# Own-token stage of a hybrid decoder block: two slots of 128 tokens taken together

## What was changed

The stage's loop goes over 8 pairs of slots (NP). The tokens of both slots lie in one tile hTB of [128, 8, 2, 160], 32 halo and 128 own columns for each slot. The gated linear unit's products take 320 columns for each weight block, with no product for the halo alone; convolution, gates, output projection and the float32 sums take 256. q and qi stay at 512 columns for each slot. The halves of the linear unit lie in a bank each (ua, ub; ub first). PE's order becomes: two token transposes of the next pair, wi, q and qi of slot 0, linear unit blocks 0 and 1, q and qi of slot 1, blocks 2 and 3, transposes of slot 0's q and qi, taps of channels 0 and 1, transposes of slot 1's, taps of channels 2 and 3, the third token transpose, four gate groups, the sums, four gate groups, the output projection. ACT and DVE follow that order, with pre of the pair after next between the evictions of the two slots' transposes. Tokens of pair 0 are loaded ahead of SP's other loads, ACT does their pre ahead of the rope tables' sines, and DVE their reciprocal and hT ahead of the tables. Dg is built in pair 0 after the linear unit, with one signal for each channel block. gT, csb, csq, mean, rstd, snT, mcs and sgas have one buffer where they had two, each twice as large; nrm is done in place in csb, its subtraction ahead of the wait for the square root. SP's load of the pair after next stands at the head of its pair, ahead of the stores; POOL's wait for a2_pc counts 16 as before, now two for each pair.

The core of the diff (the lines it takes out stand in the code above):

```diff
+            NP = NS // 2
...
+            xh = sb("xhB", [64, D], F32, s2)
+            ss3 = sb("ss3", [128, 3], F32, s2)
+            rs3 = sb("rs3", [128, 3], F32, s2)
+            hTB = two("hTB", [128, 8, 2, 160], BF16)
...
+            sgl = two("sgl", [128, 320], F32)
+            wabs = sb("wabs", [128, 16], F32, s2)
+            gT = sb("gT", [128, 4, 2, 160], BF16, s2)
+            csb = sb("csb", [128, 4, 256], F32, s2)
+            csq = sb("csq", [128, 4, 256], F32, s2)
...
+            snT = sb("snT", [128, 4, 256], BF16, s2)
...
+            USES = ([("w", "a2_wi", 1, 1), ("q0", "a2_ropeq_in", 2, 1), ("qi0", "a2_ropeqi_in", 2, 1)] +
+                    [("u%d%s" % (c, h), sem, 4, c + 1) for c in (0, 1) for h, sem in (("a", "a2_gT"), ("b", "a2_sgl"))] +
+                    [("q1", "a2_ropeq_in", 2, 2), ("qi1", "a2_ropeqi_in", 2, 2)] +
+                    [("u%d%s" % (c, h), sem, 4, c + 1) for c in (2, 3) for h, sem in (("a", "a2_gT"), ("b", "a2_sgl"))] +
+                    [("tq0", "a2_qTs", 2, 1), ("tqi0", "a2_qiTs", 2, 1), ("c0", "a2_csb", 2, 1),
+                     ("tq1", "a2_qTs", 2, 2), ("tqi1", "a2_qiTs", 2, 2), ("c1", "a2_csb", 2, 2)] +
+                    [("g%d" % g, "a2_gate", 8, g + 1) for g in range(4)] + [("st", "a2_var", 1, 1)] +
+                    [("g%d" % g, "a2_gate", 8, g + 1) for g in range(4, 8)] +
+                    [("y%d" % y, "a2_mc", 4, y + 1) for y in range(4)])
...
+                sp.dma_start(out=xh[:], in_=x_halo[0:64, :]).then_inc(sg("a2_xh"), 16)
+                for k in range(2):
+                    sp.dma_start(out=xt2[k][:], in_=x_own[k * 128:(k + 1) * 128, :]).then_inc(sg("a2_x%d" % k), 16)
...
+                def load(i):
+                    qsp.wait_ge(sg("a2_hb"), 3 * i)
+                    sp.dma_start(out=xh[:], in_=x_halo[i * 64:(i + 1) * 64, :]).then_inc(sg("a2_xh"), 16)
+                    for k in range(2):
+                        j = 2 * i + k
+                        sp.dma_start(out=xt2[k][:], in_=x_own[j * 128:(j + 1) * 128, :]).then_inc(sg("a2_x%d" % k), 16)
...
+                for i in range(NP):
+                    if i + 2 < NP:
+                        load(i + 2)
+                    for k in range(2):
...
+                    qsp.wait_ge(sg("a2_gate"), 8 * i + 8)
+                    for k in range(2):
+                        sp.dma_start(out=sga_d[2 * i + k], in_=sgas[:, k, :, :].rearrange("p a b -> p (a b)")).then_inc(sg("a2_stga"), 16)
+                    qsp.wait_ge(sg("a2_mc"), 4 * i + 4)
+                    for k in range(2):
+                        sp.dma_start(out=mc_d[2 * i + k], in_=mcs[:, k, :, :].rearrange("p a b -> p (a b)")).then_inc(sg("a2_stmc"), 16)
...
+                qpool.wait_ge(sg("a2_pc"), 2 * NP)
...
+                def transposes(i, k):
+                    qpe.wait_ge(sg("a2_hT"), (3 * i, 3 * i - 1, 3 * i + 1)[k])
+                    qpe.wait_ge(sg("a2_hb"), 3 * i + k + 1)
+                    transpose8_pe(bank[k % 2], hb4[(3 * i + k) % 4], (64, 128, 128)[k]).then_inc(sg("a2_t"), 1)
+                for k in range(3):
+                    transposes(0, k)
+                for i in range(NP):
...
+                    def glu(c):
+                        for h, col0 in (("b", WU + 512 + c * 128), ("a", WU + c * 128)):
+                            a2_bank_free(i, "u%d%s" % (c, h))
+                            for kc in range(8):
+                                ins = pe.matmul(a2_bank(i, "u%d%s" % (c, h))[:, 0:320], wB[:, kc, col0:col0 + 128],
+                                                hT[:, kc, :, :].rearrange("p a b -> p (a b)"), start=(kc == 0), stop=(kc == 7))
+                            ins.then_inc(sg("a2_pu"), 1)
+                    def taps(b):
+                        a2_bank_free(i, "c%d" % b)
+                        for c in (2 * b, 2 * b + 1):
+                            qpe.wait_ge(sg("a2_Dg"), c + 1)
+                            qpe.wait_ge(sg("a2_gT"), 4 * i + c + 1)
+                            for jj in range(31):
+                                ins = pe.matmul(a2_bank(i, "c%d" % b)[:, (c % 2) * 256:(c % 2) * 256 + 256], Dg[:, c * 31 + jj, :],
+                                                gT[:, c, :, 2 + jj:2 + jj + 128], start=(jj == 0), stop=(jj == 30))
+                        ins.then_inc(sg("a2_pc"), 1)
...
+                    def gate(g):
+                        a2_bank_free(i, "g%d" % g)
...
+                            col0 = WGC + (2 * g + m) * 128
+                            for kc in range(8):
+                                ins = pe.matmul(a2_bank(i, "g%d" % g)[:, m * 256:(m + 1) * 256], wB[:, kc, col0:col0 + 128],
+                                                hT[:, kc, :, 32:160], start=(kc == 0), stop=(kc == 7))
...
+                    if i + 1 < NP:
+                        transposes(i + 1, 0)
+                        transposes(i + 1, 1)
+                    qpe.wait_ge(sg("a2_hT"), 3 * i + 3)
...
+                    for k in range(2):
+                        for kc in range(8):
+                            ins = pe.matmul(a2_bank(i, "w")[:, 8 * k:8 * k + 8], hT[:, kc, k, 32:160], wB[:, kc, WWI:WWI + 8],
+                                            start=(kc == 0), stop=(kc == 7))
+                    ins.then_inc(sg("a2_pw"), 1)
+                    query(0)
...
+                    glu(0)
+                    glu(1)
+                    query(1)
+                    glu(2)
+                    glu(3)
+                    turned(0)
+                    taps(0)
+                    turned(1)
+                    taps(1)
+                    if i + 1 < NP:
+                        transposes(i + 1, 2)
...
+                        gate(g)
...
+                    for g in range(4, 8):
+                        gate(g)
+                    qpe.wait_ge(sg("a2_snT"), i + 1)
+                    for y in range(4):
...
+                def pre(i):
+                    rows = ((xh, 64, "a2_xh"), (xt2[0], 128, "a2_x0"), (xt2[1], 128, "a2_x1"))
+                    qact.wait_ge(sg("a2_hb"), 3 * i)
+                    for k, (xt, n, ld) in enumerate(rows):
+                        qact.wait_ge(sg(ld), 16 * (i + 1))
+                        if 3 * i + k >= 4:
+                            qact.wait_ge(sg("a2_t"), 3 * i + k - 3)
+                        ach.step(act.activation(hb4[(3 * i + k) % 4][0:n, :], xt[0:n, :], AF.Square, accum_out=ss3[0:n, k:k + 1]))
+                    ach.settle()
+                    act.activation(rs3[:], ss3[:], AF.Sqrt, bias=EPS, scale=1.0 / D).then_inc(sg("a2_rms"), 1)
+                    qact.wait_ge(sg("a2_rrms"), i + 1)
+                    for k, (xt, n, ld) in enumerate(rows):
+                        act.activation(hb4[(3 * i + k) % 4][0:n, :], xt[0:n, :], AF.Copy, scale=rs3[0:n, k:k + 1]).then_inc(sg("a2_hb"), 1)
...
+                qact.wait_ge(sg("a2_ss1"), 1)
+                pre(0)
...
+                    turned(i, 0)
+                    if i + 2 < NP:
+                        pre(i + 2)
+                    turned(i, 1)
+                    qact.wait_ge(sg("a2_csb"), 2 * i + 2)
+                    act.activation(csq[:], csb[:], AF.Square).then_inc(sg("a2_csq"), 1)
+                    gates(i, range(4))
+                    qact.wait_ge(sg("a2_pst"), i + 1)
+                    act.activation(mean[:], a2_bank(i, "st")[:, 0:256], AF.Copy, scale=1.0 / 512).then_inc(sg("a2_mean"), 1)
...
+                    gates(i, range(4, 8))
...
+                recip(0)
+                for k in range(3):
+                    hT_of(0, k)
...
+                    if i + 1 < NP:
+                        hT_of(i + 1, 0)
+                        hT_of(i + 1, 1)
+                    ropes(0)
+                    glu(0)
+                    glu(1)
+                    ropes(1)
+                    glu(2)
+                    glu(3)
+                    if i + 2 < NP:
+                        recip(i + 2)
+                    if i == 0:
+                        qdve.wait_ge(sg("a2_ld_conv"), 64)
+                        for c in range(4):
+                            for jj in range(31):
+                                ins = dve.tensor_scalar(Dg[:, c * 31 + jj, :], identf[:], wdw[:, c, jj:jj + 1], None, ALU.mult)
...
+                    for b in range(2):
...
+                    if i + 1 < NP:
+                        hT_of(i + 1, 2)
...
+                    qdve.wait_ge(sg("a2_csq"), i + 1)
+                    dch.step(dve.tensor_tensor(csb[:], csb[:], mean[:].unsqueeze(1).to_broadcast([128, 4, 256]), ALU.subtract))
+                    qdve.wait_ge(sg("a2_std"), i + 1)
...
```

More of the change, by code:

```diff
@@ L291, in build_nc @@
             qiTs2 = two("qiTs", [128, 512], BF16)
[L292 to L301, removed]
@@ L371, in a2_pe @@
                 qpe.wait_ge(sg("ld_ident"), 16)
[L373 to L387, removed]
-                    qpe.wait_ge(sg("a2_ld_wq"), 16 * 24)
[L389 to L401, removed]
```

(96 more changed lines are left out.)

208 lines of the change are left out of this document (66 added, 142 removed), and 5 rows, old and new, of the table USES.

## What the kernel has to compute

```python
h = rms_norm(x, g_mix)                      # 4 x 4096 tokens, 1024 wide
z = h @ w_in                                # 5192 columns
u_conv, q, k, v, qi, ki, wi, gc, ga = split(z)
q, k, qi, ki = rope(q), rope(k), rope(qi), rope(ki)
a, b = split(u_conv); g = a * sigmoid(b)    # 512 channels
c = depthwise_causal_conv(g, 31 taps) + b_dw
y_conv = silu(layer_norm(c)) @ w_conv_out
y_attn = dsa_attention(q, k, v, qi, ki, wi) @ w_attn_out   # top 256 keys by the indexer
m = sigmoid(gc) * y_conv + sigmoid(ga) * y_attn
x = x + m @ w_o;  x = x + hier_moe(rms_norm(x));  return rms_norm(x)
```

## Where the time went without the edit

| what | value |
|---|---|
| median of 3 runs | 2017.54 us (2005.39 to 2022.8) |
| the profiled execution's own time | 2010.02 us |
| its span on the slowest core, core 3 | 2008.4 us |
| spans of the eight cores | 1992.0 to 2008.4 us |
| PE busy | 1596.0 us, 79% of the span |
| DVE busy | 1243.1 us, 62% |
| ACT busy | 1135.4 us, 57% |
| mean granted clock of TensorE, core 3 | 0.914 |

### One profiled run, no edit

The page is one execution under the profiler, slowest core; times in us unless marked ns, Lnnn a source line. Parts: engine busy times, 40 slices in busy tenths (PEclk is TensorE's granted clock), DMA queues, the critical chain, the costliest instruction groups (busy, mean ns, idle before and its releaser), DMA issues.

```text
span 2008.4 us, 46189 instructions; the slowest of 8 cores (1992.0 to 2008.4 us)
## 1 busy us (share of the span) xinstructions
PE 1596.0 (79%) x16369; PEld 1038.9 (52%) x16369; DVE 1243.1 (62%) x2126; ACT 1135.4 (57%) x1723; POOL 412.0 (21%) x1065
## 2 busy tenths in 40 slices
PE   0788888888886899478858988888889586379998
PEld 0677788777775455122425534444556354244443
DVE  7343433434332799479999989899981264643237
ACT  1435445345433777478859888989868232213333
POOL 5000000000001000554333434343330001031124
PEclk9989989899898899789979999999989798679999
DMA  9511110201104342244333323336860789333446
GB/s 152 97 49 30 41 49 32 58 31 41 49 18 93 106 119 94 49 63 55 41 42 40 43 39 46 46 41 65 70 65 7 232 240 289 122 101 127 146 143 216
DMA packets 112093, 169.96 MB, mean 85 GB/s; under 512 B 22080, under 2 KB 73536, under 8 KB 111616
## 3 DMA queue, kind: packets, MB, share of 16 engines
q0 software_dynamic: 67840, 88.61, 25.1%
q1 hardware_dynamic: 44032, 78.40, 13.0%
HBM read 173.52 MB, written 62.39 MB: 117 GB/s over the span
## 4 chain that ended last, share of the span: by engine, by line
PE 45%; ACT 21%; DVE 13%; issue 11%; DMA 5%; POOL 2%; SPq 1%; DVEq 0%; ACTq 0%; another core or an unknown queue 0%; POOLq 0%
ACT s_Eb L1070 11%; PE bank L258 7%; PE bank L1610 7%; PE bank L440 5%; PE bank L411 4%; PE bank L973 4%; PE bank L1625 3%; PE bank L953 3%; DMA s_sgab<-sga_d 3%; ACT s_hb L1050 3%; DVE s_junk L1122 2%; PE bank L249 2%; ACT s_sc L1041 2%; ACT s_hb L461 1%; PE bank L420 1%
## 5 line engine op out<-in xcount | busy, mean ns | idle before, releaser
L1122 DVE TENSOR_SCALAR_CACHE_REDUCE s_junk<-s_sc,s_st 128x1024 uint8<-128x1024 f32 (+14 forms) x210 | 537.3, 2610 | 40.4 <-POOL s_st L914 30.8
L1070 ACT ACTIVATE s_Eb<-bank 128x1024 bf16<-128x1024 f32 x272 | 275.2, 1023 | 51.4 <-PE bank L1008 29.6
L1050 ACT ACTIVATE s_hb<-bank 128x1024 bf16<-128x1024 f32 (+1 forms) x288 | 267.6, 1036 | 29.7 <-PE bank L953 28.7
L1004 PE MATMUL bank<-s_Mb,s_ident 128*128 128x512 bf16 x544 | 209.4, 385 | 12.6 <-ACT s_sc L1041 9.9
L1008 PE MATMUL bank<-s_qTb,s_KT 128*128 128x256 bf16 x1088 | 210.9, 276 | 0.0
L973 PE MATMUL bank<-s_hb,s_sgd 128*128 128x512 bf16 (+1 forms) x576 | 184.1, 406 | 8.9 <-ACT s_hb L1050 7.4
L953 PE MATMUL bank<-s_kiT,s_qiTb 64*128 64x512 bf16 (+1 forms) x576 | 119.1, 410 | 53.7 <-ACT s_hb L1050 31.0
L1610 PE MATMUL bank<-s_wring,s_hTb 128*128 x608 | 143.7, 385 | 6.6 <-DVE s_hTb L254 5.0
L1008 PEld LDWEIGHTS bank<-s_qTb,s_KT 128*128 128x128 bf16 x1088 | 107.1, 98 | 70.9 <-issue 4.1
L953 PEld LDWEIGHTS bank<-s_kiT,s_qiTb 64*128 64x128 bf16 x576 | 33.4, 94 | 187.6 <-issue 187.4
L367 POOL DMA_DIRECT2D s_wA<-w_in x8 | 4.7, 589 | 600.0 <-PE bank L420 600.0
(11 more groups left out here) (284 smaller groups left out, 2825.1 us busy)
## 6 DMA issues: line engine op xcount, KB each, us to landing
s_wring<-wbf_d POOLq DMA_DIRECT2D x48, 512.0 KB, 12.0
s_xtA<-x_full SPq DMA_DIRECT2D x32, 512.0 KB, 3.8
s_xtB<-x_own SPq DMA_DIRECT2D x16, 512.0 KB, 4.5
wbf_d<-w_gate POOLq DMA_DIRECT2D x32, 256.0 KB, 4.6
wbf_d<-w_up POOLq DMA_DIRECT2D x32, 256.0 KB, 4.5
wbf_d<-w_down POOLq DMA_DIRECT2D x16, 512.0 KB, 15.9
s_xob<-x_own SPq DMA_DIRECT2D x16, 512.0 KB, 5.7
x_d<-s_x1r SPq DMA_DIRECT2D x16, 512.0 KB, 6.7
```

The lines of the kernel that those rows point to most:

```text
L1004: pe.matmul(pl[:, 0:512].rearrange("p (a b) -> p a b", a=4), ident[:], Mb[:, kb, :].unsqueeze(1).to_broadcast([128, 4, 128]), start=True, ...
L1050: act.activation(A4[t % 4][:, :, 0:W], pair_ap(u, W), AF.Relu).then_inc(sg("b_evict"), 1)
L1070: act.activation(E3[(block0[j] + kb) % 3][:].rearrange("p (a b) c -> p a (b c)", a=2), pair_ap(u, 512), AF.Exp, scale=ATT_SCALE).then_inc( ...
L1122: dve.tensor_scalar(junk2[n % 2][:, 0:L], sc3[j % 3][:, 0:L], st[:, 4:5], 0.0, ALU.is_ge, ALU.add, accum_out=st[:, 5:6]).then_inc(sg("b_pa ...
```

## A guess before measuring

PE was taken to bound the a2_ stage, with gaps from waits and half clock. Seven pairs falling from 72.2 to 57.3 us plus 6.6 at the start save 110.9 us, giving 1903 us, range 1882 to 1933.

## Timing with the edit

The edit saved 6.1% of the run time.

The changed kernel takes 1887.8 us (median of 4, 1885.8 to 1892.9), the kernel before 2011.5 on the same footing: a ratio of 0.9386, 95% interval 0.9328 to 0.9444. The forecast was 1903.

What follows compares the result with a forecast made beforehand.

Steps and rivals of the forecast that it cites:

- Sum of products and waits: a2_ stage, per pair: 52.2 us products, 3.2 waits, 1.9 half clock, 57.3 in all (54.8 to 61), against 72.2 before.
- the 0.2 for the bank: Per pair, PE waits 0.2 us more because its third bank is freed by a sigmoid behind another table load.
- csb: Ahead of the sums: PE's wait of 1.9 us a slot goes, as 7.3 us of products now stand between.
- Layer norm: Mean to output projection: 9.9 us against 6.9 of gates as cover; PE waits 3.0 us (2.4 to 5.2) every pair.
- Half clock: PE's work behind the one wait a pair loses 1.9 us, between 0 and 3.5; before, 2.7 a slot.
- Start: Pair 0: q begins at 46.5, Dg wait some 25 us, end at 127.5 (124 to 132) against 134.1; gain 6.6.
- POOL's loads "covered": Stage's end: POOL's weight loads for a1_ start 24 us ahead of it, where about 12 lay between, so covered.
- the 4 us added for the median: Total time: the median lay 7.5 us above the profiled execution, half of that added, 1899 to 1903.
- A: a2_ stage: granted less than full clock while dense; midway, at 0.86, a pair takes 62.8, the kernel 1946; chance 0.10.
- B: a2_ stage: other waits replace those removed, with single buffers and csq behind pre; a pair of 65 gives 1957; chance 0.10.
- C: PE's products: longer ones bring nothing, 55.8 us a pair in place of 52.2, 28 us more, 1931; chance 0.06.
- D: Slower than before: the wait ahead of the output projection drops the clock to 0.50 lastingly, some 2250 at worst; chance 0.02.

Runs made afterwards that it cites:

- e1: Changed kernel with its order kept but every product cut back to the old widths: 1906.7 us, ratio 0.9512 to the kernel before.
- e2: Changed kernel with q, qi of both slots and their transposes ahead of the linear unit again, widths kept: 1942.8 us, ratio 0.9679 to the kernel before.
- e8: Changed kernel with the sums straight behind the taps and all eight gate groups behind the sums: 1859.3 us, ratio 0.9264 to the kernel before.
- e3: Changed kernel with two gate groups ahead of the sums and six behind, not four and four: 1853.8 us, ratio 0.9230 to the kernel before.
- e4: Changed kernel with 14 unread products of 512 columns added per pair ahead of the wait for snT: 1882.0 us, ratio 0.9374 to the kernel before.
- e6: Changed kernel with the tap matrices Dg built earlier and the taps' weights loaded first: 1875.5 us, ratio 0.9367 to the kernel before.
- e5: Changed kernel with POOL's weight loads for a1_ held back to the last pair's sixth gate group: profiled execution 1891.0 us, no ratio.

## Review

### Why the prediction was right, and where it was not

- **Sum of products and waits.** A pair took 57.4 us against 57.3. That this is so close is partly luck: in a pair in the middle the products take 53.0 (57.8 - 3.2 - 1.6) where the sum had 52.4 with the 0.2 for the bank, the wait 3.2 for 3.0, the half clock 1.6 for 1.9, and the first and last of the seven pairs are shorter. e1 and e2 price two parts: 19 us for the width, 56.5 for rope hidden under the linear unit. The other 36 of the 111.5 no run prices one by one.
- **csb.** The wait went, but not for the reason that the prediction gave, 7.3 us of products in between: e8 takes most of these away and waits 0.55 us a pair. Half of csb is done while the taps' second half runs, and the table steps that held csb up before lie there too.
- **Layer norm.** The way from mean to projection is 10.1 to 10.4 us, 9.9 forecast; the wait 3.2 in most pairs, 3.0 forecast; e3 removes exactly this.
- **Half clock.** 1.6 us a pair (a projection takes 5.32 us in place of 3.70, and e4 gains as much), 1.9 forecast; on core 4 seven of the eight waits took the clock down, six for some 3 us and the last for some 7.
- **Start.** q began at 46.4 (46.5); PE waited 16.7 us for Dg, not 25, as blocks are signalled one by one and the first taps ran in between; pair 0 ended at 125.4, not 127.5. That Dg sat on the path, e6 shows.
- **POOL's loads "covered".** This step missed: it asked who waits for the weights, not what the weights delay. In the kernel before they delayed the last stores; now they are done by then, which gains 2.5 us at the border (e5).
- **The rest.** The stage gave 111.5 against 110.9. The difference to 1887.8 lies outside it: the border, 5.5 us in later stages, some 3 of them in attention, and the slowest core, 4.5 us behind the median where it was 9.2. That the later stages are shorter holds for all profiles of the new order, 1321.7 to 1328.3 us from the first key transposes on the median core; before has one profile, 1331.3, so what of it belongs to the change stays open. And the 4 us added for the median were too many: with a fourth run the median before is 2011.5, 1.5 above the profiled execution, and the changed kernel's is 2.0 above its own.
- **The rivals.** A fell: the clock stands at 1.00 in the dense stretches, and at 0.50 only behind waits. The Trainium skill, "TensorE: Matmul & The Clock Gate", Part 1, names a limit of 13/16 of the clock once three cores of a die run dense matmuls. This case's traces do not agree: with all eight cores in this stage and PE 91% busy a microsecond's clock lay between its two levels only where it changed, and in e4 it was 1.00 with PE 99% busy on every core. B, C and D didn't come: no repeated wait beyond the one forecast for snT, wide products do cost less (e1), and the clock recovered in each pair.

### What to carry to other kernels

For each wait of the busiest engine, list the chain of other engines that it stands for, and how much independent work lies beside that chain; then move independent products beside the longest chains first. That was worth more here (56.5 us for rope) than wide products (19). When batching lengthens a chain, look at its cover again: the layer norm grew from 7.0 to 10.1 us while half of the gates, 7.0 us, was left to cover it, and moving two groups behind the sums gained a further 39 us in the stage. An idle time of 3.2 us cost 1.6 us more than itself here, where the clock fell behind it.

### What the runs showed of the hardware

A wait of 3.2 us doesn't always take the clock down. On core 4 it stayed at 1.00 ahead of the projection of pair 0 (3.22 us); ahead of the seven later ones (3.22 to 3.50) it fell to 0.50 about when work resumed, for some 3 us and in the last pair for some 7. On cores 2 and 5 it fell in pair 0 (3.25) and stayed at 1.00 in two later pairs (3.22). And the last store of a stage took 7.1 to 10.0 us to land beside another queue's weight loads, and 2.3 to 2.5 when these began some 14 us earlier (e5).
